# Last-tile token sums on VectorE, down forms cut in two, identity transposes and relative rows in the opening of a decoder block

**Profiler page.** One profiled execution on the slowest core, in us unless ns is written; L12 is line 12 of the kernel. 1 busy time (PEld: TensorE's weight loads), 2 busy tenths in 40 slices (PEclk: granted clock), 3 DMA queues, 4 the chain that ended last, 5 costly groups with the idle time before them and its releaser, 6 DMA issues.

```text
span 590.4 us, 9795 instructions
## 1 busy us (share of the span) xinstructions
PE 573.6 (97%) x3498; PEld 510.2 (86%) x3498; DVE 460.9 (78%) x725; ACT 314.7 (53%) x520; POOL 133.3 (23%) x138
## 2 busy tenths in 40 slices
PE   4999999999999999989999999999999999999996
PEld 3778888888888878889999999999999988888885
DVE  3859797888758864679978787978797677898787
ACT  6625666566544545536454444445353554647752
POOL 1011111122200010094332323242424031334200
PEclk9999999999999999999999999999999999999999
DMA  8644333333223470202231313122322349999833
GB/s 291 178 118 137 107 108 107 112 104 115 65 73 114 142 281 36 108 36 73 72 143 72 140 73 142 71 101 112 108 105 72 141 143 264 290 212 206 151 143 143
DMA packets 27334, 76.82 MB, mean 130 GB/s; under 512 B 3195, under 2 KB 3195, under 8 KB 27304
## 3 DMA queue, kind: packets, MB, share of 16 engines
q1 hardware_dynamic: 18296, 54.91, 26.7%
q0 software_dynamic: 9008, 21.53, 16.7%
HBM read 69.06 MB, written 4.22 MB: 124 GB/s over the span
## 4 chain that ended last, share of the span: by engine, by line
PE 88%; DVE 6%; issue 2%; ACT 2%; DMA 1%; SPq 0%; DVEq 0%; ACTq 0%
PE bank L1725 11%; PE bank L1727 11%; PE bank L1726 11%; PE bank L1481 9%; PE bank L1483 9%; PE bank L1482 9%; PE bank L1779 5%; PE bank L1783 5%; PE bank L1781 5%; PE bank L1607 3%; PE bank L1595 2%; PE bank L1519 2%; PE bank L1585 1%; PE bank L1583 1%; DMA x_sb<-in_x 1%
## 5 line engine op out<-in xcount | busy, mean ns | idle before, releaser
L1725 PE MATMUL bank<-tok_hi,form_hi 128*128 128x256 f32 x320 | 90.7, 284 | 1.0 <-DVE sp_v L1323 1.0
L1727 PE MATMUL bank<-tok_hi,form_lo 128*128 128x256 f32 x320 | 90.6, 283 | 0.0
L1726 PE MATMUL bank<-tok_lo,form_hi 128*128 128x256 f32 x320 | 90.6, 283 | 0.0
L1481 PE MATMUL bank<-hn_hi,w_hi 128*128 128x512 f32 (+2 forms) x200 | 78.8, 394 | 0.0
L1483 PE MATMUL bank<-hn_hi,w_lo 128*128 128x512 f32 (+2 forms) x200 | 77.0, 385 | 0.0
L1482 PE MATMUL bank<-hn_lo,w_hi 128*128 128x512 f32 (+2 forms) x200 | 76.8, 384 | 0.0
L1725 PE MATMUL bank<-hn_hi,form_hi 128*128 128x256 f32 x240 | 67.9, 283 | 0.0
L1726 PE MATMUL bank<-hn_lo,form_hi 128*128 128x256 f32 x240 | 67.9, 283 | 0.0
L1727 PE MATMUL bank<-hn_hi,form_lo 128*128 128x256 f32 x240 | 67.9, 283 | 0.0
L1725 PEld LDWEIGHTS bank<-tok_hi,form_hi 128*128 128x128 f32 x320 | 61.4, 192 | 1.4 <-DVE sp_v L1323 0.8
L1727 PEld LDWEIGHTS bank<-tok_hi,form_lo 128*128 128x128 f32 x320 | 61.4, 192 | 0.0
(11 more groups left out here) (192 smaller groups left out, 1396.3 us busy)
## 6 DMA issues: line engine op xcount, KB each, us to landing
raw<-in_w_in_units SPq DMA_DIRECT2D x24, 512.0 KB, 3.3
raw<-in_w_gate_units SPq DMA_DIRECT2D x22, 512.0 KB, 3.3
raw<-in_w_up_units SPq DMA_DIRECT2D x22, 512.0 KB, 4.2
down_x<-in_w_down POOLq DMA_DIRECT2D x15, 512.0 KB, 11.3
down_y<-in_w_down SPq DMA_DIRECT2D x10, 512.0 KB, 15.5
raw<-in_w_out SPq DMA_DIRECT2D x8, 512.0 KB, 3.3
q_lh<-q_hl POOLq DMA_DIRECT2D x12, 256.0 KB, 2.8
down_x<-in_w_down SPq DMA_DIRECT2D x5, 512.0 KB, 4.0
```

Of the source, the lines that this page charges most:

```text
L1481: nc.tensor.matmul(out_ap, sh, mh, start=first, stop=False)
L1725: nc.tensor.matmul(out_ap, sh, mh, start=first and k == 0, stop=False, skip_group_check=True)
L1726: nc.tensor.matmul(out_ap, sh, ml, start=False, stop=False, skip_group_check=True)
L1727: mm = nc.tensor.matmul(out_ap, sl, mh, start=False, stop=k == HK - 1, skip_group_check=True)
```

**Starting point.**

| what | value |
|---|---|
| time, median of 3 runs | 594.51 us (591.62 to 595.57) |
| time of the profiled execution | 592.11 us |
| its span | 590.4 us |
| TensorE (PE) busy | 573.6 us, 97% |
| VectorE (DVE) busy | 460.9 us, 78% |
| ScalarE (ACT) busy | 314.7 us, 53% |
| GpSimd (POOL) busy | 133.3 us, 23% |
| granted TensorE clock, mean | 0.999 |
| idle of VectorE before the two `rstd` reciprocals of the last tile | 1.87 us and 1.54 us |
| idle of VectorE before its first `hn_lo` of the opening | 1.43 us |
| the two `rel_row` copies on VectorE | 0.68 us and 0.27 us |
| one 128x512 subtract of VectorE with GpSimd silent | 0.68 us |
| the subtract that makes `da_lo` of the first down product | 3.09 us |

**Computes.**

```
hn   = rms_norm(x, g_pre_mix);  proj = hn @ w_in
moba = attention with relative bias rel_bias[bucket(q - k)]   # 6 heads
fox  = attention with summed log forget gates                 # 6 heads
conv = gate_b * causal_conv3(gate_c * h)                      # 256 channels
x    = x + rms_norm(concat(moba, fox, conv) @ w_out, g_post_mix)
h2   = rms_norm(x, g_pre_ffn)
out  = x + rms_norm((silu(h2 @ w_gate) * (h2 @ w_up)) @ w_down, g_post_ffn)   # D_FF 2816
```

**Patch.** The relative-position rows (two matmuls against a one-hot table) move from the projection to the opening, after the transposes of the second tile, into other banks; their tables are loaded by GpSimd's queue instead of SyncE's, and TensorE waits for their copies before its first product. Transposes of the identity into a bank that is overwritten later are put ahead of the tiles (16, 1, 2, 0 of them). The first half of the token sums goes from GpSimd to VectorE, two ahead of the last tile's first reciprocal and two ahead of its second. The low part of each down form, and the sums that it is made of, are done in two parts (6 and 5 of 11 blocks) between the weight groups. Low and high parts of the second down weight group come earlier, and the first accumulating loads of `down_x` wait until the matching part of `down_y` has landed.

```diff
...
+DOWN_PARTS = (slice(0, 6), slice(6, DK))
...
+WARM = (16, 1, 2, 0)
...
-            sp.dma_start(relb[0:BUCKETS, :], rel_bias).then_inc(tables_in, 16)
-            sp.dma_start(onehot[:, :], bucket_onehot).then_inc(tables_in, 16)
...
+            pool.dma_start(relb[0:BUCKETS, :], rel_bias).then_inc(tables_in, 16)
+            pool.dma_start(onehot[:, :], bucket_onehot).then_inc(tables_in, 16)
...
-            def token_sums(c):
+            def token_sums():
...
-                first, second = h2_f[c], h2_f[c + 2]
-                cols = slice(P * c, P * (c + 1))
+                first, second = h2_f[1], h2_f[3]
+                cols = slice(P, HALF)
...
+                pool.wait_ge(tok_sum, 4)
...
-                pool.wait_ge(tok_sum, 4 * c + 1)
+                pool.wait_ge(tok_sum, 5)
...
-                pool.wait_ge(tok_sum, 4 * c + 3)
+                pool.wait_ge(tok_sum, 7)
...
-            pool.wait_ge(h2_f_done, 6)
-            token_sums(0)
...
-            token_sums(1)
+            token_sums()
...
+                pool.wait_ge(down_in["y"][g], 16)
...
-                    act_e.wait_ge(down_sum, n - 1)
+                    act_e.wait_ge(down_sum, 2 * (n - 1))
...
+                    down_hi(1)
...
-            down_hi(1)
...
+            dve.wait_ge(rel_done, 1)
+            nc.vector.tensor_copy(rel_row[:, 0:SEQ], bank[0:N_MOBA, PROJ[0], :]).then_inc(rel_copied, 1)
+            nc.vector.tensor_copy(rel_row[:, SEQ:REL], bank[0:N_MOBA, PROJ[1], 0:REL - SEQ]).then_inc(rel_copied, 1)
...
-            dve.wait_ge(rel_done, 1)
-            nc.vector.tensor_copy(rel_row[:, 0:SEQ], bank[0:N_MOBA, OBANK, :]).then_inc(rel_copied, 1)
-            nc.vector.tensor_copy(rel_row[:, SEQ:REL], bank[0:N_MOBA, VTBANK, 0:REL - SEQ]).then_inc(rel_copied, 1)
...
+            def token_sum(m):
+                cols = slice(0, P)
+                b11, b21 = h2_f[0][:, 0:HK, :], h2_f[0][:, HK:KT, :]
+                b12, b22 = h2_f[2][:, 0:HK, :], h2_f[2][:, HK:KT, :]
+                to, in0, in1, needs = ((T1, b12, b11, 0), (T3, b22, b12, 0), (T2, b22, tok_f[:, T1, :, cols], 1),
+                                       (T4, b21, tok_f[:, T2, :, cols], 3))[m]
+                if m == 0:
+                    dve.wait_ge(h2_f_done, 6)
+                    dve.wait_ge(mix_done, TT)
+                if needs:
+                    dve.wait_ge(tok_sum, needs)
+                nc.vector.tensor_tensor(tok_f[:, to, :, cols], in0, in1, ALU.subtract).then_inc(tok_sum, 1)
...
+                if t == TT - 1:
+                    token_sum(0)
+                    token_sum(1)
...
+                if t == TT - 1:
+                    token_sum(2)
+                    token_sum(3)
...
-            def down_form_lo(n):
+            def down_form_lo(n, part):
...
+                k = DOWN_PARTS[part]
...
-                nc.vector.tensor_tensor(da_lo[n % 2][:, :, :], down_form(n), da_hi[n % 2][:, :, :], ALU.subtract
-                                        ).then_inc(da_lo_done, 1)
+                nc.vector.tensor_tensor(da_lo[n % 2][:, k, :], down_form(n)[:, k, :], da_hi[n % 2][:, k, :],
+                                        ALU.subtract).then_inc(da_lo_done, 1)
+            def down_sums(n, part):
...
-            def down_sums(n):
+                k = DOWN_PARTS[part]
...
-                    dve.wait_ge(down_sum, n - 2)
-                    dve.wait_ge(da_lo_done, n)
+                    dve.wait_ge(down_sum, 2 * (n - 2))
+                    dve.wait_ge(da_lo_done, 2 * n)
...
-                nc.vector.tensor_tensor(down_s[:, :, :], in0, in1, op).then_inc(down_sum, 1)
+                nc.vector.tensor_tensor(down_s[:, k, :], in0[:, k, :], in1[:, k, :], op).then_inc(down_sum, 1)
...
-                    down_form_lo(0)
+                    down_form_lo(0, 0)
...
-                    down_lo(0)
+                    down_form_lo(0, 1)
...
+                else:
+                    down_lo(0)
...
+                if not more:
+                    down_lo(1)
...
-            down_lo(1)
...
-                if g == 2 and 2 <= n + 1 <= 5:
-                    down_sums(n + 1)
+                if g in (1, 2) and 2 <= n + 1 <= 5:
+                    down_sums(n + 1, g - 1)
+                if g in (4, 5) and s < 6 * DG:
+                    down_form_lo(n + 1, g - 4)
...
-                    down_form_lo(n + 1)
...
+            def warm(t, n):
+                for _ in range(n):
+                    nc.tensor.transpose(bank[:, XT_BANKS[0], P * t:P * (t + 1)], ident[:, :], ident[:, :])
+            def relative_rows():
+                pe.wait_ge(tables_in, 32)
+                pe.wait_ge(after_set, 1)
+                nc.tensor.matmul(bank[0:N_MOBA, PROJ[0], :], relb[:, :], onehot[:, 0:SEQ], start=True, stop=True)
+                nc.tensor.matmul(bank[0:N_MOBA, PROJ[1], 0:REL - SEQ], relb[:, :], onehot[:, SEQ:REL], start=True,
+                                 stop=True).then_inc(rel_done, 1)
...
+                warm(t, WARM[t])
...
+                if t == 1:
+                    relative_rows()
...
-            def relative_rows():
-                pe.wait_ge(tables_in, 32)
-                pe.wait_ge(after_set, 1)
-                nc.tensor.matmul(bank[0:N_MOBA, OBANK, :], relb[:, :], onehot[:, 0:SEQ], start=True, stop=True)
-                nc.tensor.matmul(bank[0:N_MOBA, VTBANK, 0:REL - SEQ], relb[:, :], onehot[:, SEQ:REL], start=True,
-                                 stop=True).then_inc(rel_done, 1)
...
+            pe.wait_ge(rel_copied, 2)
...
-            relative_rows()
...
-                pe.wait_ge(da_lo_done, n + 1)
+                pe.wait_ge(da_lo_done, 2 * (n + 1))
...
-            pe.wait_ge(da_lo_done, DOWN_PRODUCTS)
+            pe.wait_ge(da_lo_done, 2 * DOWN_PRODUCTS)
```

**Outcome.**

| kernel | median | range |
|---|---|---|
| before, 6 runs beside the changed kernel | 593.81 us | 591.09 to 595.57 |
| changed, 6 runs | 586.49 us | 585.19 to 587.13 |

A forecast was written before the change was run, and what follows sets the result against it. The prediction took TensorE, busy for 97% of the span, to bound the kernel. Its terms, 1.0 + 0.3 + 1.7 + 0.4 + 0.8 = 4.2 us, became 4.5 with small queueing gains: 590.0 us, range 587.0 to 593.0.

The forecast's parts named there:

- TensorE sets this time: Whole kernel: TensorE, busy 97% of the span, bounds it; only less TensorE work or shorter TensorE waits move the end.
- The relative rows leave the product run: Opening: the rows hold TensorE's projection products about 1.0 us; moved to where TensorE waits for normalized tiles, that goes.
- their copies would fall into idle time of VectorE: Opening: the rows' two copies, together 0.95 us, fit before VectorE's first low part, where it was idle 1.43 us.
- The identity transposes fill idle time and speed the first real work: Opening: they fill idle time; first real transposes and products may run somewhat faster, put at 0.3 us.
- VectorE's last step ends sooner: Last tile: step returns from 3.96 to 1.3 us, gaining TensorE 1.7; VectorE keeping up gains 0.4 at pair products.
- Cutting the down forms in two: Down forms: splitting a 3.09 us subtract removes a 0.6 us TensorE wait and mostly another of 0.4: 0.8 us.
- Later parts are off the path: After the first down-form waits: the later parts do not affect the end time, so no gain was counted.
- The sum: Whole kernel: 1.0 + 0.3 + 1.7 + 0.4 + 0.8 = 4.2 us, with small queueing gains 4.5 us.
- small queueing gains: Around the priced places: small extra gains that raise the summed 4.2 us to 4.5 us.
- The starting point: Time of the kernel before, 594.5 us, from which the forecast 4.5 us was taken to give 590.0 us.
- The strongest way to the other side: Opening: tables on GpSimd's queue land late or delay x, TensorE waits, opening grows some 6 us, giving 596.5 us.

**Why the prediction was right in most of its mechanisms and missed in its sizes and its starting point.**

The forecast was 590.0 us from 594.5, with 587.0 as the lower end; 586.49 was measured, against 593.81 for the kernel before beside it. The main cause of the measured outcome is waits of TensorE that VectorE ended, which the change removed: with only the first four token sums put back on GpSimd the kernel took 589.05 us, and with only the down forms in one piece again, and their second weight group in its old place, 588.27 us. That is 2.6 and 1.8 us; the opening, changed alone, is worth 0.9 us by medians and 1.6 by traces.

- **"TensorE sets this time."** Right. It is busy for 98% of the changed kernel's span, and the chain that ended last is 96% TensorE against 88%.
- **The relative rows leave the product run, 1.0 us.** Right in the traces: 1.0 us. The medians agree less closely: with the rows alone put back the kernel took 587.72 us, 1.2 more, and with rows and tables put back 587.09 us, 0.6 more, in runs some of which also had a lower clock in the opening. That their copies would fall into idle time of VectorE held as well.
- **The identity transposes fill idle time and speed the first real work, 0.3 us.** Too low, and their part was misread. Before, six transposes of a tile took 1.14 us of weight loads, and with 16 identity transposes ahead a later tile's six took 0.64. TensorE had been at about half pace. The page *TensorE: Matmul & The Clock Gate* of the Trainium skill ("What's actually happening") states that the array starts at 1.2 GHz and is released to 2.4 GHz by activity; the durations agree, while the granted clock reads 1.00 in both. Without these transposes the moved rows ran at that pace too and delayed the third tile by 1.3 us. The opening as a whole is worth 1.6 us at equal arrival of x, against 1.3 predicted.
- **Without GpSimd's token sums beside it, VectorE's last step ends sooner: 1.7 us at the last tile and 0.4 us at the first pair of products.** The mechanism was right and shown. That step went from 3.96 to 1.28 us, and back to 3.96 with the four sums back on GpSimd. The page *SBUF — State Buffer* of the Trainium skill ("Who interferes with whom") states that a VectorE instruction with two inputs in SBUF contends with a GpSimd instruction that reads SBUF; this step has two such inputs, and the trace agrees. Moving the four sums behind the step, still on GpSimd, gave 591.18 us, because GpSimd's weight sums and with them VectorE's first forms came later. The terms were a little low: 1.9 us at the tile and 0.65 at the pair, 2.5 in sum and not 2.1.
- **Cutting the down forms in two, 0.8 us. This step failed.** It measured 1.9 us in the traces and 1.8 by the times. It was read from the waits, 0.6 and 0.4 us, which count only what lies beyond the modelled end of a matmul. The distances between the starts of products told 0.89 and 0.69 us lost. "Later parts are off the path" was wrong too: before the fourth down product a 3.08 us subtract cost 0.36 us, with no wait named for it.
- **The sum.** By the traces, 1.6 + 1.9 + 0.65 + 1.9 us makes about 6.0, where 4.5 was forecast, 0.3 of it for small queueing gains that no row priced. The two traces differ by 6.9 us; most of the rest is that x's third tile landed 0.7 us sooner in one execution than in the other, which other executions show to be chance (7.46 to 8.50 us among kernels with the same loads).
- **The starting point, 594.5 us. This step failed too.** The 4.5 us were taken off the median of three runs, while every row came from an execution of 592.1 us. The kernel before falls into two groups of runs, around 591.9 us and from 594 us up, and the change brings 5.4 us against the lower one. Taken off 591.9, the forecast 4.5 would have given 587.4 us. So of the 3.5 us between 590.0 and 586.49, 2.6 are the starting point and 0.9 the sum.
- **The measured 7.3 us** therefore also holds something no trace explains. The parts by their medians bring 5.3 us, 2.6, 1.8, and 0.9 for the opening changed alone, which accounts for the 5.4 against the lower group. The upper group, which lifts the median of before, was gone with each variant tried, whether one part was undone or only the opening changed. Taking out the new wait of GpSimd's accumulating loads, putting back the rows alone, and putting back rows and tables together did not bring it back; the tables' queue by itself was not tried. Its cause stays open. A smaller effect of this kind was traced: in both kernels without identity transposes that kept the new wait (589.1 us each), `down_y` landed late, the wait passed this on to the loads of `down_x`, and TensorE lost 2.1 to 2.3 us in the down stage.
- **The strongest way to the other side**, tables landing late and stalling the opening by 6 us, did not happen. The one-hot table landed at about 8.3 us, in time for its use at 9.04; in one execution it came late by 0.2 us. What the move did depend on was TensorE's pace when the rows came.

**What to carry to other kernels.**

Where matmuls overlap, size a wait of TensorE by the distance between the starts of its products and not by the idle time named: here 1.4 us of named waits were 2.2 us of lost time, and a further 0.36 us had no name. Before moving work off a saturated engine into idle time, look at the pace of the engine in that idle time: a stretch ahead that keeps TensorE at work can decide whether the move pays. When two engines slow each other, moving the work later is not the same as moving it away; ask what stands behind it in that engine's list. And where a kernel's times fall into groups, take the forecast gain off the group that the trace belongs to: here that choice was 2.6 us.

**What the runs showed that was not expected.**

- A stop of TensorE costs more than itself. With the four token sums moved late on GpSimd, TensorE stood idle for 3.1 us at the first pair. Behind that the granted clock fell to 0.50, the 1.2 GHz level, and for over 3 us products of 256 columns started 0.21 us apart instead of 0.12, which cost about 1.4 us more. Stops of 0.4 to 1.7 us in the last tile, at the first pair and in the down stage left the clock at 1.00.
- The granted clock does not show the slow pace of the opening. It reads 1.00 from 0 us on in the kernel before, while a tile's transposes go at half pace. A fall appears in two openings, both with the identity transposes kept and the rows back in the product run: 0.50 from 13 to 16 us with the rows alone back, and from about 8 to 15 us with tables and rows back. The execution with the second took 587.55 us, within 1.1 us of the changed kernel's median.
- With the sums back on GpSimd, VectorE's step of 1.28 us lost 2.68 us, about the length of two of GpSimd's subtracts (1.29 and 1.27 us), though VectorE's row begins before both. GpSimd's own fourth subtract was stretched from 1.3 to 2.15 us.
